# Expert loop in groups of four, with a ring-slot assignment of its own

## The diff under test

`UNROLL` goes from 8 to 4, so there are eight groups of 24 chunks in place of four of 48. The first group's chunks keep the cyclic slots (`early_slot`); TensorE now has the first group written out ahead of its loop, which runs over groups 1 to 6. VectorE and ScalarE loop over groups 0 to 6, in bodies of four. The looped groups and the last have a new fixed assignment (`body_slot`): four of the ten slots take three chunks of a body, eight chunks apart, and six take two, twelve apart. A load waits for the later of the use of its slot's previous chunk and the use of the chunk ten before it, so in a body half of the chunks wait for the chunk eight before and half for that ten before. In the kernel before all wait for the chunk ten before, except the first eight of a body, which wait for that eight before.

```diff
-UNROLL = 8
+UNROLL = 4

+def early_slot(j):
+    return ring_slot(HEAD + j)
+
 def body_slot(j):
-    return ring_slot(HEAD + j)
+    if j % 8 in (2, 3, 6, 7):
+        j = j % 8
+    elif j >= NSLOT + 2:
+        j = j - 12
+    return ring_slot(HEAD + BODY + j)

 def body_before(j):
-    return j - NSLOT if j >= NSLOT else max(m for m in range(BODY) if m % NSLOT == j) - BODY
+    same = [m - BODY * w for w in (0, 1) for m in range(BODY) if body_slot(m) == body_slot(j) and m - BODY * w < j]
+    return max(*same, j - NSLOT)
...
+def early_full(j, r):
+    s = early_slot(j)
+    earlier = sum(1 for m in range(j) if early_slot(m) == s)
+    return 16 * (HEAD_FILLS[s] + earlier + 1) + r * (16 * ROUND_FILLS[s])
...
@@ load_body
-                    s = body_slot(j)
+                    s = early_slot(j) if head else body_slot(j)
...
+            def wait_chunk(q, g, r):
+                if isinstance(g, int) and g == 0:
+                    pe.wait_ge(big_full[early_slot(q)], early_full(q, r))
+                    return big(early_slot(q))
+                pe.wait_ge(big_full[body_slot(q)], body_full(q, g, r))
+                return big(body_slot(q))
...
-                with pe.Fori(0, GROUPS - 1) as g:
+                for u in range(UNROLL):
+                    expert_step(r * E + u, 0, r, u)
+                with pe.Fori(1, GROUPS - 1) as g:
                     for u in range(UNROLL):
                         expert_step(r * E + g * UNROLL + u, g, r, u)
```

More of the change, by code:

```diff
@@ L100 @@
 PER_ROUND = E * EC
+def early_slot(j):
+    return ring_slot(HEAD + j)
 def body_slot(j):
-    return ring_slot(HEAD + j)
+    if j % 8 in (2, 3, 6, 7):
[3 more added lines that the diff above has]
+    return ring_slot(HEAD + BODY + j)
 def body_before(j):
-    return j - NSLOT if j >= NSLOT else max(m for m in range(BODY) if m % NSLOT == j) - BODY
+    same = [m - BODY * w for w in (0, 1) for m in range(BODY) if body_slot(m) == body_slot(j) and m - BODY * w < j]
+    return max(*same, j - NSLOT)
 HEAD_FILLS = [sum(1 for i in range(HEAD) if ring_slot(i) == s) for s in range(NSLOT)]
+EARLY_FILLS = [sum(1 for j in range(BODY) if early_slot(j) == s) for s in range(NSLOT)]
 BODY_FILLS = [sum(1 for j in range(BODY) if body_slot(j) == s) for s in range(NSLOT)]
 END_FILLS = [sum(1 for j in range(BODY) if body_slot(j) == s and j not in HOLE) for s in range(NSLOT)]
-ROUND_FILLS = [HEAD_FILLS[s] + (GROUPS - 1) * BODY_FILLS[s] + END_FILLS[s] for s in range(NSLOT)]
+ROUND_FILLS = [HEAD_FILLS[s] + EARLY_FILLS[s] + (GROUPS - 2) * BODY_FILLS[s] + END_FILLS[s] for s in range(NSLOT)]
 def head_full(i, r):
@@ L122, in head_full @@
     return 16 + r * (16 * ROUND_FILLS[s])
+def early_full(j, r):
+    s = early_slot(j)
+    earlier = sum(1 for m in range(j) if early_slot(m) == s)
+    return 16 * (HEAD_FILLS[s] + earlier + 1) + r * (16 * ROUND_FILLS[s])
 def body_full(j, g, r):
     s = body_slot(j)
-    earlier = sum(1 for m in range(j) if body_slot(m) == s)
-    return g * (16 * BODY_FILLS[s]) + r * (16 * ROUND_FILLS[s]) + 16 * (HEAD_FILLS[s] + earlier + 1)
+    before = HEAD_FILLS[s] + EARLY_FILLS[s] - BODY_FILLS[s] + sum(1 for m in range(j) if body_slot(m) == s)
+    return g * (16 * BODY_FILLS[s]) + r * (16 * ROUND_FILLS[s]) + 16 * (before + 1)
 def mixer_table():
@@ L1495, in down, with wait_down @@
                     ins.then_inc(chunk_used, 1)
-            def wait_down(c, g, r, u):
-                q = u * EC + GU + c
+            def wait_chunk(q, g, r):
+                if isinstance(g, int) and g == 0:
+                    pe.wait_ge(big_full[early_slot(q)], early_full(q, r))
+                    return big(early_slot(q))
                 pe.wait_ge(big_full[body_slot(q)], body_full(q, g, r))
                 return big(body_slot(q))
+            def wait_down(c, g, r, u):
+                return wait_chunk(u * EC + GU + c, g, r)
             def expert_step(n, g, r, u, end=0):
@@ L1530, in expert_step @@
                     if k % 2 == 0:
-                        pe.wait_ge(big_full[body_slot(c)], body_full(c, g, r))
-                    gate_up(k, big(body_slot(c)), xg_of((u + 1) // 2, (u + 1) % 2, k))
+                        src = wait_chunk(c, g, r)
+                    gate_up(k, src, xg_of((u + 1) // 2, (u + 1) % 2, k))
                 pe.wait_ge(actT_sb, n + 1)
```

## The program it belongs to

```python
logits = xf @ router_w + router_b                  # (256, 32)
top_vals, top_idx = lax.top_k(logits, 4)
combine = softmax(top_vals) scattered to (256, 32)
for e in range(32):
    gu = xf @ w_gate_up[e] + b_gate_up[e]
    gate, up = minimum(gu[:, :1024], 7), clip(gu[:, 1024:], -7, 7)
    y = ((up + 1) * gate * sigmoid(1.702 * gate)) @ w_down[e] + b_down[e]
    moe += combine[:, e:e+1] * y
h = h + moe
```

## Baseline

| | before |
|---|---|
| median time of 3 runs, us | 1074.87 |
| profiled execution, us | 1076.84 |
| its span, us | 1074.9 |
| TensorE busy | 1014.7 us (94%) |
| VectorE busy / ScalarE busy | 281.7 / 109.3 us |
| mean granted TensorE clock | 0.996 |
| bytes moved by DMA | 425.94 MB, mean 396 GB/s |
| chain that ended last | PE 61%, DMA 37%, issue 1% |

### Its profile

One profiled execution on the slowest core, in us unless ns is written; L12 is line 12 of the kernel. 1 busy time (PEld: TensorE's weight loads), 2 busy tenths in 40 slices (PEclk: granted clock), 3 DMA queues, 4 the chain that ended last, 5 costly groups with the idle time before them and its releaser, 6 DMA issues.

```text
span 1074.9 us, 12213 instructions
## 1 busy us (share of the span) xinstructions
PE 1014.7 (94%) x4893; PEld 419.3 (39%) x4893; DVE 281.7 (26%) x629; ACT 109.3 (10%) x224; POOL 31.8 (3%) x31
## 2 busy tenths in 40 slices
PE   8999999999999989999989799989999998899997
PEld 5765464333333333333333233333333333233332
DVE  2442543222222222222222122212221222222222
ACT  2132131000000000000000000000000000000001
POOL 0610100000000000000000000000000000000000
PEclk9999999999999999999999999999999999999999
DMA  9954679999999999999999999999999999999995
GB/s 301 348 228 144 250 311 376 429 427 428 428 428 428 428 423 427 428 427 427 428 428 426 427 427 428 428 428 426 428 428 427 428 429 427 427 427 427 426 424 220
DMA packets 38888, 425.94 MB, mean 396 GB/s; under 512 B 3984, under 2 KB 5008, under 8 KB 14416
## 3 DMA queue, kind: packets, MB, share of 16 engines
q1 hardware_dynamic: 37600, 424.07, 94.7%
q10 hardware_dynamic: 1232, 1.05, 0.3%
HBM read 424.06 MB, written 1.05 MB: 395 GB/s over the span
## 4 chain that ended last, share of the span: by engine, by line
PE 61%; DMA 37%; issue 1%; DVE 0%; ACTq 0%; ACT 0%; SPq 0%; DVEq 0%
DMA ring<-in_w_down 36%; PE bank L1472 24%; PE bank L1491 12%; PE bank L1439 4%; PE bank L1097 4%; PE bank L1452 4%; PE bank L1135 3%; PE bank L1324 3%; PE bank L1408 1%; DMA ring<-in_w_in 1%; PE bank L1484 1%; PE bank L1457 1%; PE bank L1143 1%; PE bank L1153 0%; PE bank L1446 0%
## 5 line engine op out<-in xcount | busy, mean ns | idle before, releaser
L1472 PE MATMUL bank<-ring,xT 128*64 128x512 f32 x2048 | 455.4, 596 | 4.5 <-issue 1.9
L1491 PE MATMUL bank<-ring,xT 128*64 128x512 f32 x992 | 222.6, 595 | 38.2 <-DMA ring<-in_w_down 38.2
L1472 PEld LDWEIGHTS bank<-ring,xT 128*64 128x64 f32 x2048 | 142.0, 137 | 275.1 <-issue 255.4
L1009 DVE TENSOR_TENSOR h<-h,bank 128x512 f32<-128x512 f32 x128 | 81.9, 682 | 264.8 <-PE bank L1452 264.8
L1491 PEld LDWEIGHTS bank<-ring,xT 128*64 128x64 f32 x992 | 69.2, 137 | 188.5 <-issue 129.9
L963 DVE TENSOR_TENSOR xT<-bank,table 128x512 f32<-128x512 f32 x30 | 20.7, 691 | 215.5 <-PE bank L1439 215.5
L1452 PE MATMUL bank<-area 64*128 64x512 f32 x256 | 72.9, 648 | 0.9 <-ACT area L663 0.9
L995 DVE TENSOR_SCALAR area<-bank 128x512 f32<-128x512 f32 x32 | 22.1, 692 | 193.3 <-PE bank L1472 193.3
L1439 PEld LDWEIGHTS bank<-area,xr 128*128 128x128 f32 x480 | 59.1, 197 | 30.2 <-issue 30.2
L1439 PE MATMUL bank<-area,xr 128*128 128x128 f32 x480 | 64.9, 289 | 5.7 <-issue 5.7
L1097 PE MATMUL bank<-ring,xT 128*128 128x512 f32 (+1 forms) x128 | 52.0, 545 | 4.1 <-DMA ring<-in_w_in 4.0
(11 more groups left out here) (191 smaller groups left out, 410.0 us busy)
## 6 DMA issues: line engine op xcount, KB each, us to landing
ring<-in_w_gate_up SPq DMA_DIRECT2D x128, 2048.0 KB, 35.9
ring<-in_w_down SPq DMA_DIRECT2D x61, 2048.0 KB, 38.4
ring<-in_w_in SPq DMA_DIRECT2D x10, 1024.0 KB, 16.0
ring<-in_w_down SPq DMA_DIRECT2D x12, 512.0 KB, 21.6
ring<-in_w_out SPq DMA_DIRECT2D x4, 1024.0 KB, 15.3
ring<-in_mixer_table SPq DMA_DIRECT2D x1, 1136.0 KB, 16.9
xT<-in_xT SPq DMA_DIRECT2D x4, 272.0 KB, 4.6
ring<-in_w_in ACTq DMA_DIRECT2D x4, 256.0 KB, 8.8
```

Of the source, the lines that this page charges most:

```text
L1009: V.tensor_tensor(o, o, bank[b[j]][:], ALU.add).then_inc(add_sb, 1)
L1472: ins = T.matmul(bank[f][CAP * j:CAP * (j + 1), :], lhs, src[:, c0:c0 + 512], start=False, stop=(k == KT - 1))
L1491: ins = T.matmul(o[CAP * j:CAP * (j + 1), :], left[:, i, CAP * c:CAP * (c + 1)], src[:, i * D + j * 512:i * D + (j + 1) * 512], start=(c = ...
```

## A guess before measuring

The prediction took the DMA engines' weight stream at about 427 GB/s as the bound: 0 us for the weights, at most 0.5 us either way for instructions, turns absorbed by slack, giving 1074.9 us, range 1073.3 to 1077.0.

## On the chip

About level: a run takes 0.44% less time than it did.

The kernel after takes 1070.11 us (median of 5 runs, 1069.89 to 1070.38) against 1074.77 us for the kernel before (5 runs, 1074.12 to 1075.99): 4.66 us less, a ratio of 0.9956 with a 95% interval of 0.9946 to 0.9967.

What follows compares the result with a forecast made beforehand.

Steps and rivals of the forecast that it cites:

- some 3 us of slack an expert: In the experts: TensorE takes 26.6 us an expert against 29.4 us for its six chunks' loads, 2.8 us of slack.
- at most 0.5 us either way for instructions fetched, which all together are 0.72 MB: Whole kernel: instruction fetches, 0.72 MB in all, change the time by at most 0.5 us either way.
- The longer chain of loop turns: TensorE's expert loop: some three more turns at 3.4 us, 10 us of waiting, none of it reaching the end.
- The shorter reach of the ring: Weight loads: reach falls from ten chunks to eight for half of them, and the DMA engines do not run dry.
- the tightest point: Third chunk of the first loop body: issued at 261 us, 12 us ahead, 7 us of transfers queued before it.
- at each loop body: Strongest way to be slower: the shorter queue leaves a 1 us gap at each of six bodies, 1081 us; slower 0.12.

## Review

### Why the prediction was wrong

**The main cause.** The kernel is faster by 4.66 us because TensorE's loop body of four experts (69 KB of code) is fetched once and held, while the body of eight (138 KB) was fetched anew at every turn. Those fetches share the DMA engines with the weights, and the weight stream sets the end. With TensorE's loop alone put back to eight experts, in the new kernel, the time is 1074.87 us, that of the kernel before (ratio 1.0006), and the instruction packets of TensorE's queue go from 18 back to 43. With that loop written out in full (39 packets, no turn) it is 1074.84 us, and with half of it written out (31 packets) 1071.89 us.

The Trainium skill, in "Runtime: NRT & Kernel Launch", section "Instruction fetch mechanics", gives TensorE 128 KiB for instructions, refilled in blocks of 16 KiB. The packets of this queue are of 16 KB, and the two bodies lie on either side of that size; no run here places the limit closer than between 69 and 138 KB. The same section says that a taken branch whose target is outside the current window of two pages forces a fetch. Here the measurement decides otherwise: the loop of 69 KB turned five times without one instruction packet between 377 and 980 us, where the DMA queues of the kernel after hold the weights alone:

```profile
q1 hardware_dynamic: 17742, 258.40, 100.7%
```

**What bounds the kernel.** The prediction said that from 188 us on the DMA engines' rate of 427 GB/s sets the end and that TensorE has some 3 us of slack an expert. That held: in both kernels nearly every slice from the eighth on runs at 426 to 430 GB/s, and TensorE waits for a load in every expert after about 500 us. It took the rate for a constant, though. It is mostly 427 to 428 before and 428 to 429 after, and one part in 428 of the 870 us from 188 us on is 2 us.

**The step that failed: "at most 0.5 us either way for instructions fetched, which all together are 0.72 MB".** It went wrong twice. It did not ask whether the body is fetched once or at every turn, though the page beside the size of the compiled program had the sign of it: 0.72 MB on that queue, where TensorE's whole program is 0.375 MB. The change removed 26 of the 44 packets (and 5 of 12 small ones), 0.47 MB. And it priced fetched code by its bytes. What the change removed comes to 1.1 us by its bytes at 427 GB/s, already more than the 0.5 us allowed, and it was worth 4.7 us.

**Why a fetched packet costs more than its bytes.** When GpSimd was made to fetch 80 small packets of code during the experts, the kernel took 1118.95 us; with the same instructions in a body that is held, 1069.91 us. So 0.66 MB cost 49.0 us, or 0.61 us a packet of 8 KB, as long as one DMA engine takes for a packet of 16 KB of weights. At the end of that run the DMA rate stood at 28 GB/s, a sixteenth of the full 428, its packets one behind the other: one engine was behind and the ring waited for it. The kernel counts a load as landed when its semaphore has gone up by all of 16, so the last part sets it. The Trainium skill, in "DMA: Bandwidth & Descriptors", section "iDMA fabric — 4 AXI ports for 8 engines, asymmetric across TPBs", says in an explanation that it marks as unconfirmed that a bulk load runs at the pace of its slowest engine; the 28 GB/s here agree. For TensorE's own fetches the last loads fit this, in the DMA rates of 1050 to 1066 us (0.4 us a slice), of the kernel before, of the kernel after, and of the kernel after with TensorE's loop alone back at eight experts:

```profile
GB/s 399 410 410 430 389 399 410 420 399 410 410 410 410 399 358 297 246 266 246 266 256 297 215 215 205 215 205 215 195 164 174 143 113 92 72 31 0 0 0 0
```

```profile
GB/s 440 379 461 358 451 369 451 369 430 328 297 246 236 164 102 72 61 31 31 10 0 0 0 0 0 0 0 0 0 0 0 0 0 0 0 92 369 292 374 292
```

```profile
GB/s 389 348 328 317 348 410 430 358 410 379 389 389 410 430 389 379 266 184 236 195 215 205 215 205 215 225 184 174 82 82 41 61 41 20 0 0 0 0 0 0
```

Before, the rate takes 8.8 us from where it starts to fall to nothing, over half of it between 200 and 300 GB/s; after, 4.4 us; with the loop of eight in the new ring, 7.2 us. The long end comes back with the fetches and not with the ring, and a rate of half of 428 is that of some eight engines. These last loads are 1.6 us of the gain; the other 2.8 us come while the stream runs at full rate. Which engines carry TensorE's code is not in the trace, so how 26 packets come to 4.7 us is argued here and not shown.

**The longer chain of loop turns.** The prediction added some three turns of 3.4 us for TensorE and let them vanish in its slack. The turns cost nothing, as it said, but for another reason: with the body held there is no stall. The turn of the kernel after, near 384 us, in its chain (start, length):

```profile
379.83 4.29 PE bank L1509 x20
384.12 2.08 PE bank L1457 x16
386.20 1.06 PE bank L1470 x4
387.26 0.55 PE bank L1426 x4
387.82 6.87 PE bank L1490 x32
```

The gather (L1457) follows the down products (L1509) without a gap. At the same place the kernel before stood still twice, and once more for 3.4 us at 614 us:

```profile
386.44 2.35 issue
...
392.55 1.86 issue
```

That the slack would have swallowed the stalls is shown too: the kernel with eight experts a turn has stalls of 3.2 and 3.1 us, the one written out has none, and both take 1074.8 to 1074.9 us.

**The shorter reach of the ring.** The prediction had loads still some 12 us ahead at the tightest point, with 7 us of transfers queued before them, and no gap. The issues of 200 to 300 us (count, size, median us to landing), before and then after:

```profile
ring<-in_w_gate_up SPq DMA_DIRECT2D x15, 2048.0 KB, 19.8
ring<-in_w_down SPq DMA_DIRECT2D x8, 2048.0 KB, 18.4
```

```profile
ring<-in_w_gate_up SPq DMA_DIRECT2D x14, 2048.0 KB, 16.8
ring<-in_w_down SPq DMA_DIRECT2D x8, 2048.0 KB, 14.8
```

The time from issue to landing is shorter by 3 to 4 us. But at the place that the prediction had worked out as the tightest, near 261 us, the DMA engines did run short. The rates of 250 to 275 us (0.6 us a slice), before and then after:

```profile
GB/s 419 419 472 419 419 419 419 446 472 419 419 419 419 419 419 446 419 446 419 419 419 419 419 419 419 419 419 419 419 419 419 419 419 446 419 419 446 446 446 419
DMA packets 732, 10.67 MB, mean 427 GB/s; under 512 B 81, under 2 KB 81, under 8 KB 81
```

```profile
GB/s 472 393 419 419 419 446 419 419 419 446 419 419 419 419 419 419 262 315 419 419 419 433 446 419 419 419 419 446 419 446 419 472 419 472 419 419 446 472 446 419
DMA packets 723, 10.56 MB, mean 422 GB/s; under 512 B 78, under 2 KB 78, under 8 KB 78
```

The new kernel moves 0.11 MB less, which is 0.3 us at 428 GB/s, and every kernel here with the new slots has this dip, of 0.3 to 0.6 us; in the slices of the page of the kernel after it comes once and not at each loop body. At 258.7 us, when the load in question was issued, one load was left in the queue, which landed 4.6 us later, where the prediction had 7 us of transfers. So the step was right in that the new slot assignment hardly touches the time and wrong in that nothing runs dry. That it hardly touches the time is shown by the kernel after with TensorE's loop alone at eight experts: with the new slots it takes 1074.87 us against 1074.77 us before. What the assignment does is keep a reach of eight in a body of 24 chunks on ten slots.

### What to carry to other kernels

When a kernel is bound by its DMA stream, count the instruction packets of the page per loop turn: if they come again at every turn, the body is not held, and a smaller body can gain even where the engine that runs it has slack. Size the loop body of each engine in bytes of code, and choose the unrolling so that it is held; writing the loop out in full was no cure here, as all its code is then fetched once, in nearly as many packets (39 where the loop of eight has 43), and cost the same. Price such fetches by a run and not by their bytes.

### What the runs showed of the hardware that was not expected

- A TensorE body of 69 KB turned five times without fetching; one of 138 KB fetched 10 or 11 packets of 16 KB a turn. A GpSimd body of 13 KB is held (9 packets on q14 in all), one of 38 KB is not (89).
- 80 packets of 8 KB of GpSimd's code cost 49.0 us of a stream that is bound by DMA, 0.61 us each. The loss was not visible at once: the slices still stood near 427 GB/s up to about 530 us, though the fetches had begun at about 160 us; they ended near 823 us. That the ring, full of loads that TensorE had not yet reached, hid the loss so long is argued and not shown.
- The kernels with fewer TensorE fetches were steadier: 1069.9 to 1070.4 us over five runs after (18 packets), 1071.7 to 1072.1 over six with half of the loop written out (31), 1072.9 to 1076.8 over ten with all of it written out (39), and 1073.9 to 1077.5 over eleven with TensorE's loop back at eight (43).
